# Sixteen of the 24 full convolution units of each group computed by GpSimd and VectorE in place of TensorE

### What is the reference?

```python
u = rmsnorm(h, norm1_w)
z, xbc, dt_raw, g_lru, x_lru = split(u @ w_in)
# SSD mixer, 2 groups of 8 heads
xbc = silu(causal_dwconv(xbc, conv_w, conv_b))   # 4 taps, one filter per channel
xs, b_in, c_in = split(xbc)                      # 1024 + 256 + 256 channels
# chunked scan over 17 chunks of 128, then y * silu(z), a norm,
# beside it an RG-LRU mixer, w_out, and a gated feed-forward block
```

### What was edited?

The units of channel tiles 1, 2, 3 and 5 with 512 columns (16 of 24 full ones in each group) are computed apart from TensorE: GpSimd multiplies by the first tap into an f32 buffer in SBUF, VectorE does the other three taps as multiply-adds in place, four tiles in turn so that each waits for one that is four instructions back, and ScalarE reads the buffer in place of a PSUM bank. There are eight buffers for a group. VectorE's copies of the transposed tiles are placed between the column groups.

```diff
-        csT = carve(M_LW + 8 * KB, [16, 16, 128], F32)
+        csT = carve(M_C1 + 12 * KB, [16, 16, 128], F32)
+        cacc = [[carve(M_YS + i * 2 * KB, [128, 512], F32) for i in range(8)], [carve(M_LW + i * 2 * KB, [128, 512], F32) for i in range(8)]]
...
-        RING = [[e for e in CONV[g] if e[0] != "tr"] for g in range(2)]
+        def by_dve(e):
+            return e[0] == "cv" and e[2] >= 1 and e[1] in (1, 2, 3, 5)
+
+        RING = [[e for e in CONV[g] if e[0] != "tr" and not by_dve(e)] for g in range(2)]
+        CVPE = [e for e in CONV[0] if e[0] == "cv" and not by_dve(e)]
+        CVDVE = [e for e in CONV[0] if by_dve(e)]
+        NPE, NDVE = len(CVPE), len(CVDVE)
...
+            def first_taps(g):
+                for m, e in enumerate(CVDVE):
+                    ct, (o, n) = e[1], GRP[e[2]]
+                    ccg = g * 4 + ct if ct < 4 else 2 * ct + g
+                    if m >= 8:
+                        past = CVDVE[m - 8]
+                        pool.wait_ge(s_cv, 30 * g + (4 - past[2]) * 6 + CT_ORDER.index(past[1]) + 1)
+                    pool.tensor_scalar(out=cacc[g][m % 8][:, 0:n], in0=pre[:, ct, o:o + n], scalar1=cws[:, ccg, 0:1], scalar2=1.0, op0=ALU.mult,
+                                       op1=ALU.mult).then_inc(s_cv0, 1)
+
             for g in range(2):
+                if g == 0:
+                    pool.wait_ge(s_pre, NX)
+                else:
+                    pool.wait_ge(s_p1a, (N1 + 1) // 2)
+                    pool.wait_ge(s_p1d, N1 // 2)
+                    pool.wait_ge(s_gn, 16)
+                    pool.wait_ge(s_ymm, 16)
+                    pool.wait_ge(s_omm, 16)
+                first_taps(g)
...
+            def conv_taps(g, gi):
+                o, n = GRP[gi]
+                units = [e for e in CVDVE if e[2] == gi]
+                for k in range(1, 4):
+                    for e in units:
+                        ct, m = e[1], CVDVE.index(e)
+                        ccg = g * 4 + ct if ct < 4 else 2 * ct + g
+                        acc, src = cacc[g][m % 8], pre[:, ct, o + k: o + k + n]
+                        if k == 1:
+                            dve.wait_ge(s_cv0, NDVE * g + m + 1)
+                        else:
+                            dve.wait_ge(s_cvt, 3 * (NDVE * g + m - m % 4) + 4 * (k - 2) + m % 4 + 1)
+                        dve.scalar_tensor_tensor(out=acc, in0=src, scalar=cws[:, ccg, k:k + 1], in1=acc, op0=ALU.mult, op1=ALU.add).then_inc(s_cvt, 1)
...
             for g in range(2):
-                for t, c in enumerate(TR_ORDER):
-                    n = tn(c)
-                    dve.wait_ge(s_ctr, 17 * g + t + 1)
-                    dve.tensor_copy(out=xb_all[:n, c, :], in_=Pb[6 + t % 2][:n, 0:640]).then_inc(s_xb, 1)
+                if g == 1:
+                    dve.wait_ge(s_p1a, (N1 + 1) // 2)
+                conv_taps(g, 4)
+                conv_taps(g, 3)
+                for c in TRS[1]:
+                    xb_copy(g, c)
+                conv_taps(g, 2)
+                for c in TRS[2]:
+                    xb_copy(g, c)
+                conv_taps(g, 1)
+                for c in TRS[3] + TRS[4]:
+                    xb_copy(g, c)
                 state_add(g, 0)
...
-                    act.wait_ge(s_cvmm, 30 * g + (4 - gi) * 6 + CT_ORDER.index(ct) + 1)
-                    act.activation(out=dst, in_=P[bk][:, 0:n], func=AF.Silu, bias=cbcol[:, ccg:ccg + 1]).then_inc(s_cv, 1)
+                    if by_dve(e):
+                        m = CVDVE.index(e)
+                        act.wait_ge(s_cvt, 3 * (NDVE * g + m - m % 4) + 8 + m % 4 + 1)
+                        csrc = cacc[g][m % 8][:, 0:n]
+                    else:
+                        act.wait_ge(s_cvmm, NPE * g + CVPE.index(e) + 1)
+                        csrc = P[bk][:, 0:n]
+                    act.activation(out=dst, in_=csrc, func=AF.Silu, bias=cbcol[:, ccg:ccg + 1]).then_inc(s_cv, 1)
```

More of the change, by code:

```diff
@@ L240, in build @@
         s_cvmm = sem("conv_mm")
+        s_cvt = sem("conv_taps")
+        s_cv0 = sem("conv_first_tap")
         s_cv = sem("conv_written")
@@ L777, in conv_unit @@
             def conv_unit(g, e):
+                if by_dve(e):
+                    return
                 idx = RING[g].index(e)
@@ L1225, in lru_constants, with xb_copy @@
                                       in1=lv[:, cc, 0:4].unsqueeze(2).to_broadcast([128, 4, 128]), op=ALU.mult).then_inc(s_lc_dve, 1)
+            def conv_taps(g, gi):
[11 more added lines that the diff above has]
+                        dve.scalar_tensor_tensor(out=acc, in0=src, scalar=cws[:, ccg, k:k + 1], in1=acc, op0=ALU.mult, op1=ALU.add).then_inc(s_cvt, 1)
+            def xb_copy(g, c):
+                n, t = tn(c), TR_ORDER.index(c)
+                dve.wait_ge(s_ctr, 17 * g + t + 1)
+                dve.tensor_copy(out=xb_all[:n, c, :], in_=Pb[6 + t % 2][:n, 0:640]).then_inc(s_xb, 1)
             dve.wait_ge(s_k[5], 16)
+            dve.wait_ge(s_k[0], 16)
             for g in range(2):
-                for t, c in enumerate(TR_ORDER):
-                    n = tn(c)
-                    dve.wait_ge(s_ctr, 17 * g + t + 1)
-                    dve.tensor_copy(out=xb_all[:n, c, :], in_=Pb[6 + t % 2][:n, 0:640]).then_inc(s_xb, 1)
+                if g == 1:
[10 more added lines that the diff above has]
+                    xb_copy(g, c)
                 state_add(g, 0)
@@ L1482, in conv_unit @@
             def conv_unit(g, e):
-                idx = RING[g].index(e)
-                bk = 1 + (idx + ((NX + 16) % 4 if g == 0 else 0)) % 4
+                if not by_dve(e):
+                    idx = RING[g].index(e)
+                    bk = 1 + (idx + ((NX + 16) % 4 if g == 0 else 0)) % 4
                 if e[0] == "z":
```

### Where does the old version spend its time?

One profiled execution on the slowest core, in us unless ns is written; L12 is line 12 of the kernel. 1 busy time (PEld: TensorE's weight loads), 2 busy tenths in 40 slices (PEclk: granted clock), 3 DMA queues, 4 the chain that ended last, 5 costly groups with the idle time before them and its releaser, 6 DMA issues.

```text
span 1153.5 us, 18235 instructions; the slowest of 8 cores (1144.2 to 1153.5 us)
## 1 busy us (share of the span) xinstructions
PE 1062.8 (92%) x5859; PEld 506.7 (44%) x5968; DVE 584.7 (51%) x768; ACT 513.1 (44%) x1065; POOL 256.7 (22%) x256
## 2 busy tenths in 40 slices
PE   2899987799888789999999999999999999999997
PEld 1355444344444344444445554444444444444443
DVE  3651157840489837998955553333333333334444
ACT  4424568974587737888433361111111111114443
POOL 6500058830487641432300000000000000000000
PEclk9899988999999989999999999999999999999999
DMA  9643614520547454110592019006300280001112
GB/s 199 170 75 38 96 44 88 110 56 1 74 103 120 74 158 62 19 19 8 169 226 45 2 35 149 1 1 79 59 1 1 33 132 1 1 1 55 74 73 92
DMA packets 46538, 79.09 MB, mean 69 GB/s; under 512 B 5984, under 2 KB 31840, under 8 KB 46448
## 3 DMA queue, kind: packets, MB, share of 16 engines
q0 software_dynamic: 29920, 28.87, 19.4%
q1 hardware_dynamic: 16528, 49.05, 15.7%
HBM read 98.27 MB, written 8.52 MB: 93 GB/s over the span
## 4 chain that ended last, share of the span: by engine, by line
PE 78%; DVE 6%; ACT 6%; issue 5%; DMA 4%; DVEq 0%; ACTq 0%; POOL 0%; SPq 0%; POOLq 0%
PE P L1057 13%; PE P L1063 13%; PE P L1079 12%; PE P L687 5%; PE P L969 5%; PE P L939 4%; PE P L961 4%; PE P L792 4%; PE P L773 2%; DMA arena<-w_in 2%; PE P L908 2%; PE P L917 2%; PE P L922 2%; ACT arena L1509 2%; PE P L680 2%
## 5 line engine op out<-in xcount | busy, mean ns | idle before, releaser
L1664 ACT ACTIVATE arena<-P 128x512 f32<-128x512 f32 x88 | 52.6, 597 | 340.9 <-PE P L1057 340.8
L1405 DVE TENSOR_TENSOR arena<-arena,P 128x512 bf16<-128x512 f32 x88 | 60.6, 688 | 238.8 <-PE P L1063 228.7
L1057 PE MATMUL P<-arena 128*128 128x512 bf16 x691 | 165.3, 379 | 1.2 <-DVE arena L1373 0.5
L1063 PE MATMUL P<-arena 128*128 128x512 bf16 x688 | 164.8, 379 | 0.8
L1079 PE MATMUL P<-arena 128*128 128x512 bf16 x690 | 157.1, 378 | 5.0 <-DVE arena L1413 2.9
L1413 DVE TENSOR_TENSOR arena<-arena,P 128x512 f32<-128x512 f32 x128 | 87.6, 687 | 56.4 <-PE P L1079 56.0
L1079 PEld LDWEIGHTS P<-arena 128*128 128x128 bf16 x704 | 64.7, 97 | 94.9 <-issue 29.2
L1063 PEld LDWEIGHTS P<-arena 128*128 128x128 bf16 x704 | 68.9, 98 | 83.0
L1057 PEld LDWEIGHTS P<-arena 128*128 128x128 bf16 x704 | 68.8, 98 | 83.0 <-issue 0.6
L1424 ACT ACTIVATE arena<-arena 128x1024 bf16<-128x1024 f32 (+1 forms) x49 | 51.7, 1056 | 89.5 <-DVE arena L1373 54.9
L1509 ACT ACTIVATE arena<-arena,ldc 128x128 f32<-128x128 f32 x256 | 79.2, 388 | 0.0
(11 more groups left out here) (174 smaller groups left out, 1582.1 us busy)
## 6 DMA issues: line engine op xcount, KB each, us to landing
arena<-x SPq DMA_DIRECT2D x32, 512.0 KB, 7.6
arena<-cs_rows SPq DMA_DIRECT2D x32, 512.0 KB, 5.6
out<-arena SPq DMA_DIRECT2D x16, 512.0 KB, 2.6
arena<-w_in POOLq DMA_DIRECT2D x12, 512.0 KB, 9.1
arena<-w_out SPq DMA_DIRECT2D x8, 512.0 KB, 5.9
arena<-w_in POOLq DMA_DIRECT2D x3, 1024.0 KB, 21.2
arena<-w_gate POOLq DMA_DIRECT2D x2, 1536.0 KB, 16.0
arena<-w_up POOLq DMA_DIRECT2D x2, 1536.0 KB, 25.5
```

The costliest lines, as they stand in the source:

```text
L1057: mm = pe.matmul(P[bg][:, :], lhsT=wgs[sl][:, kc, f * 128:(f + 1) * 128], rhs=u2T[:, kc, tg * 512:(tg + 1) * 512], start=kc == 0, stop=kc ...
L1063: mm = pe.matmul(P[bu][:, :], lhsT=wus[sl][:, kc, f * 128:(f + 1) * 128], rhs=u2T[:, kc, tg * 512:(tg + 1) * 512], start=kc == 0, stop=kc ...
L1405: dve.tensor_tensor(out=hb[:, f, :], in0=sgb[step % 2], in1=P[2 + step % 2][:, :], op=ALU.mult).then_inc(s_hf, 1)
```

### What were the times without the change?

| | |
|---|---|
| time, median of 3 runs | 1154.58 us (1151.92 to 1154.64) |
| the profiled execution: its time, its span | 1155.28 us, 1153.5 us |
| spans of the eight cores | 1144.2 to 1153.5 us |
| granted TensorE clock of the cores, mean | 0.978 to 0.986 |
| busy, share of the span: PE | 1062.8 us, 92% |
| DVE, ACT, POOL | 584.7 us (51%), 513.1 us (44%), 256.7 us (22%) |
| chain of waits: PE, DVE, ACT, issue, DMA | 78%, 6%, 6%, 5%, 4% |
| DVE busy in 113.0 to 130.0 us, and in 250.0 to 275.0 us | 0 |

### What did the forecast say?

VectorE was to bound group 0's convolution in place of TensorE, and the later part of group 1's. 1154.6 + 9.1 (group 0) - 2.4 (group 1) = 1161.3, plus 1 us for clock and contention: 1162 us, range 1156 to 1172.

### Did it help?

The edit cost 1.0% of the run time.

| | before | with the change |
|---|---|---|
| time, median | 1154.61 us | 1166.44 us |
| ratio of the runs, 95% interval | | 1.0104 (1.0086 to 1.0122) |
| span of the profiled execution | 1153.5 us | 1164.9 us |
| PE, DVE, POOL busy | 1062.8, 584.7, 256.7 us | 1046.4, 658.1, 288.8 us |
| granted clock, mean of a core | 0.978 to 0.986 | 0.960 to 0.967 |

The times are medians of all executions of a kernel, some of which are longer because one die runs at a lower clock, and the ratios are of the fast executions alone. By the ratio the kernel is about 12 us slower. TensorE is busy 16 us less, VectorE 73 us more, GpSimd 32 us more.

The account below looks back on a forecast made before the run.

Parts of the forecast that it names:

- VectorE sets the end of group 0, from about 116.4 to 156.4 us: Group 0's convolution: VectorE works alone from about 116.4 us, 48 multiply-adds (35.8 us) and two sets of copies, to 156.4.
- A multiply-add costs 0.745 us: VectorE, both groups: each 512-column multiply-add takes 0.745 us; at the 0.88 us median the kernel would take about 1172 us.
- GpSimd's first taps keep ahead: Group 0: GpSimd's first taps start once its weight load is issued, at about 115.7 us, and stay ahead of VectorE.
- VectorE may meet GpSimd: Possible clash of the two engines, covered with a TensorE clock drop at chunk loop start by 1 us added.
- Group 0 comes out 9 us longer: Group 0's last transposes start near 159.1 us in place of 150.03, shifting the end by +9 us.
- the lump of 1 us for clock and contention: 1 us added to 1161.3 for TensorE's clock perhaps dropping at chunk loop start and VectorE perhaps meeting GpSimd.
- Group 1 wins 2.4 us: Group 1: 7 us of convolutions saved, some 3 given back in bank waits; last transposes near 298 us, not 300.28.
- A cheaper multiply-add on the bf16 source would turn it round at 0.55 us: Strongest opposite case: group 0 ends as before, group 1 saves 8 us or more, 1146 us; faster by over 0.3%: 0.07.

### Why was the prediction right on the whole, and where it missed?

It said 1162 us, 1156 to 1172, slower with 0.80; the kernel took 1166.44 us (12 us slower by the ratio, 7.4 foretold).

**The main cause of the measured outcome**: the convolution of group 0 was a stretch of 31.3 us bound by TensorE, and became one of 42.1 us bound by VectorE. VectorE could not start before 117.2 us, as GpSimd's first tap stood behind a weight load that waits for ScalarE, and then had 48 multiply-adds of 0.66 us, nine of them stretched to about 1.10 and one to 1.68 by GpSimd's first taps, with copies between that TensorE waited for (13.1 us in four waits). With the change in group 0 alone the kernel took 1164.58 us (ratio 1.0094), in group 1 alone 1153.72 us (1.0008). With the 64 saved matmuls put back as mere load, group 0 took 42.0 us: what TensorE was relieved of had no value there.

- *VectorE sets the end of group 0, from about 116.4 to 156.4 us.* Right in mechanism and nearly in size: 117.2 to 158.7.
- *A multiply-add costs 0.745 us.* Mis-sized, and not seen, as two errors nearly cancelled. The duration in the trace is 0.74 but starts are 0.66 apart, 48 x 0.66 = 31.7 us in place of 35.8; contention with GpSimd then adds nine times 0.44 us or a little less and 1.0 for a slow first one, some 5 us. With GpSimd's first taps left out but for one a group, so that VectorE started as late but ran alone, the stage to the last transposes fell from 36.2 to 31.2 us and the kernel to 1154.85 us.
- *GpSimd's first taps keep ahead.* They do, and a multiply-add that runs beside one takes 0.44 us more. With the first eight taps moved ahead, and nothing left out, only the three multiply-adds beside later taps were slow. The prediction had it as "VectorE may meet GpSimd" within 1 us. The Trainium skill names the shared pair of ports in "SBUF — State Buffer", section "SBUF: two separate sides": a VectorE instruction with two SBUF inputs and a GpSimd instruction that reads SBUF lock each other out for the whole instruction. The trace agrees in kind; in size a pair takes 1.10 us where 0.66 and 0.69 would add to 1.35.
- *Group 0 comes out 9 us longer.* 10.1 at the start of the last transposes, 10.8 at the stage's end. The transposes and copies at half clock are the remainder (5.9 in place of 5.2 us); they were in the lump of 1 us for clock and contention, which was too small.
- *Group 1 wins 2.4 us, as TensorE loses 7 us of convolutions ahead of the first copies and gives back some 3 in waits, so that these come near 275 us.* This step failed, in the size of the give-back. That time is 30.5 us behind the group's first matmul; the first copies came at 32.2 (33.6 before), so of the 7 us some 5.6 were given back: 3.67 in the wait for VectorE's first tile, and most of the rest, by an estimate, to the half clock behind it, from 270.5 to 273.9 us. 1.1 us was left at the start of the last transposes, and from there to the end of the stage 6.4 us passed, at a granted clock of 0.50, in place of 5.2: 61.0 us in all against 60.9. Contention has the larger part in it: with one first tap a group left on GpSimd, no multiply-add slowed and the same start, the group took 57.1 us, and with no first taps at all, and VectorE free to start earlier, 54.7.
- *A cheaper multiply-add on the bf16 source would turn it round at 0.55 us.* It was 0.66. Group 0 did not get back to where it had been even with all first taps left out and a start at 95.9 us: it still took 27.9 us to its last transposes against 26.1 before. Half the multiply-adds stand behind TensorE's transposes and the copies in VectorE's order. That kernel took 1149.41 us (ratio 0.9959), and of its two convolution stages only group 1's was shorter than before. What a multiply-add of 0.55 us would do was not shown.

Where the loss of group 0 went, by stage length to the last transposes: 10.1 us in all. 5.0 of it goes when contention alone is removed (one first tap a group left on GpSimd), and 3.3 more, 8.3 together, when VectorE can also start early (no first taps). With nothing left out, and the first eight taps moved ahead of the weight load, 7.2 goes (kernel 1158.73 us); that move takes away the late start and seven of the ten slowed multiply-adds at once, so it is not the price of the late start alone. What the last 0.7 us of transposes owe to the clock alone was not isolated, nor was a smaller share of tiles tried.

In the sum, 1161.3 us before 1 us was added for clock and contention, group 0 was 1.7 us too short and group 1 2.5; with these it is 1165.5, where the kernel took 1166.44. That group 0 came so near is in part luck, as a pace that was too slow stood in for the contention that was left out.

### What carries over to other kernels?

Before work is moved off a busy engine, lay the receiving engine's instructions in its own order beside what it must still serve: a total of idle time there says little if the work can't start early or if copies that others wait for stand behind it. Look at the first instruction of the moved work too: here one position in GpSimd's order, behind an unrelated wait, left VectorE idle for 14 us, and moving eight taps ahead of it, which also kept most of them out of VectorE's way, made the kernel 6 us faster. And a helper engine can slow the one it helps: a multiply-add beside a first tap took 0.44 us more, and the ten slowed ones cost the stage 5.0 us.

### What did the runs show of the hardware?

- A VectorE multiply-add of 512 columns (bf16 and f32 in SBUF, f32 out) is recorded with 0.74 us, but starts 0.66 us after the last one; over 48 that is 4 us.
- That instruction and a GpSimd multiply by a column, 0.69 us alone, run at 1.10 us each when both are going, in step with one another.
- TensorE's granted clock fell to 0.50 within a stage that had been at 1.00 all through, in a stretch of 8 us in which TensorE had 0.49 us of matmuls. With 5.27 us of matmuls in the same stretch it stayed at 1.00, and fell later in the stage. It can come back when the work is over: behind 6 us with 5.23 us of matmuls it was 1.00 for 3 us without one.
